# GpSimd issues a tile's two late modulation loads ahead of the sum of the tile's key rotation

## The chip, the cores and the metric

The kernel runs on the 8 cores of one Trainium2 chip, one sample of the batch to a core, with no traffic between the cores. The time is that of the slowest core, in microseconds (us). One execution was also profiled; every row shown here is from its slowest core, core 3, unless another core is named.

## The reference

A diffusion backbone of two layers over 2048 latent tokens and 256 context tokens, with 1024 channels. Every layer starts by turning a conditioning vector into six vectors per stream:

```
def adaln(cvec, w_mod, b_mod):
    m = jax.nn.silu(cvec) @ w_mod + b_mod
    return m.reshape(cvec.shape[0], 6, D_MODEL)
...
hl = modulate(rmsnorm(lat, norm1[l]), m_lat[:, 0], m_lat[:, 1])
zl = hl @ w_in[l]
kl, vl = kv_heads(zl[..., OFF_K:OFF_SC], k_gain)
```

The first two of the six (shift and scale) are needed for the first norm of a layer, the other four only after the attention. The projection `zl` feeds keys and values, a short convolution, a 2-D Fourier mixing and a pooling; the keys are normalised and rotated (`apply_rope`: `xr * cos + rot * sin`). Gated sums, an output projection and a gated feed-forward part with a convolution follow.

## The kernel before, in words

Tokens lie along the free axis in five tiles: tile 0 is the context (256 columns), tiles 1 to 4 are latent (512 columns each). Five programs, one for each engine, are written out by hand, and each engine runs its own in order; semaphores join them. There is no scheduler: the order of the source is the order on the chip.

The modulation of layer 0 is computed in 24 blocks of 256 columns of `w_mod`. A block is 32 weight tiles against two columns (`mod_block`, on TensorE), and its weights, 512 KB as they lie in SBUF, come by a load that GpSimd issues (`load_mod`). All weights of this kind go through `ring`, a buffer of four slots. Blocks 0 to 7 (shift and scale) are done while the input is turned in; the first four slots are then given to two blocks of the input projection (`win` 0 and 1, which stay there for the key, value and Fourier products of all tiles, slots 0 and 1) and to the modulation blocks from 8 on, which take turns in the other two: even blocks in slot 2, odd ones in slot 3. So the load of block b may go out when the matmuls of block b-2 are done.

The stretch of the change is the one in which keys, values and Fourier columns are made, tile after tile. The programs there:

- TensorE (`kvf`): for tile t the key product, the value product, for t above 0 modulation block 7+2t, the two Fourier products, then the head: a sum of squares (`hss`) and, for t above 0, the rotation product (`hrot`). Behind `kvf`, modulation block 8+2t. So tile 1 has block 9 in its middle and block 10 behind it.
- ScalarE: `shift1` of tile t+1 (the normed tile gets its shift, L1147), then `kvf` of tile t: the squares of the keys (`hsq`, L1154), copies out of PSUM, the norm factor.
- VectorE: `scale1` of tile t+2 (eight multiplications of 128x512, L1375) stands behind the key head of tile t and behind the read-out of the modulation block that follows it (`modT`, L1342). The head is `y` (L1384), `t1` (L1390), `t2` (L1393, needs `hrot`), and the final product into `KTt` (L1400), which waits for GpSimd.
- GpSimd (`rotate`, L1701): the sum `t1 + t2` of the rotation, and the loads (`load`, L1688).
- SyncE issues other loads on a queue of its own, the matrices `dftl` of the Fourier stage among them (L1850), through three buffers.

Behind the five tiles comes the Fourier stage along the tokens, then the convolution, with `win` 2 and up.

Of the kernel before, what the change touches and what calls it, by code (L numbers as in the profile page):

```python
# [205 lines left out]
class Book:  # L206
# [10 lines left out]
    def up(self, sem, *names, frees=(), step=1):  # L217
        n = self.level.get(sem.name, 0) + step
        self.level[sem.name] = n
        for k in names:  # L220
            self.stands[k] = (sem.name, n)
        for k in frees:
            self.ends.setdefault(k, []).append((sem.name, n))
        return sem, step

    def at(self, *name):
        return [self.first.stands[name]] if self.first else []
# [280 lines left out]
def build_once(first):  # L508
# [24 lines left out]
    with contextlib.ExitStack() as es:  # L533
# [65 lines left out]
        def tf_at(name, W=512):  # L599
            return tf[:, tfp.slot[name], 0:W]  # L600
# [1081 lines left out]
        def gpsimd_program(e):  # L1682
            pool = Queue(e, sems)

            def load(name, src, n=2048):

                pool.wait_ge(free(*ringp.prior[name]))
                e.dma_start(out=ring_at(name)[:, 0:n], in_=src).then_inc(*up(ring_in[ringp.slot[name]], name, step=16))  # L1688

            def load_mod(l, blk):  # L1690
                load(("wmod", l, blk), wmod_d[l, blk].rearrange("p k c -> p (k c)"))

            def load_in(l, i):
                load(("win", l, i), win_d[l, i].rearrange("p k c -> p (k c)"))

            def rotate(h):
                W = CW[h[3]]
                if h[3] > 0:
                    t1 = tf_at(("t1", h), W)
                    pool.wait_ge(at("t1", h), at("t2", h))  # L1700
                    e.tensor_tensor(t1, t1, tf_at(("t2", h), W), ALU.add).then_inc(*up(rot_done, ("t12", h), frees=[("t2", h)]))  # L1701
# [13 lines left out]
            for l in range(DEPTH):  # L1715
# [2 lines left out]
                    load_mod(0, 8)  # L1718
                    load_mod(0, 9)
                for ti in range(5):  # L1720
                    rotate(("k", l, 0, ti))
                    for blk in range(8 + 2 * ti, 10 + 2 * ti) if l == 0 and ti else []:
                        load_mod(0, blk)
                for i in range(2, 8):
                    load_in(l, i)
                    for blk in {3: [18, 19, 20], 4: [21, 22], 5: [23]}.get(i, []) if l == 0 else []:
                        load_mod(0, blk)
# [162 lines left out]
        with nc.Block() as block:  # L1890
            @block.tensor
            def _(e):
                tensor_program(e)

            @block.scalar
            def _(e):
                scalar_program(e)

            @block.vector
            def _(e):  # L1900
                vector_program(e)

            @block.gpsimd
            def _(e):
                gpsimd_program(e)

            @block.sync
            def _(e):
                sync_program(e)
# [27 lines left out]
```

## Time and profile before

| | us |
|---|---|
| median of 3 runs | 2974.92 (2973.24 to 2975.59) |
| the profiled execution, its own time | 2971.92 |
| its span on the slowest core (core 3) | 2970.3 |
| its spans on all cores | 2958.1 to 2970.3 |
| TensorE busy | 2695.0 (91% of the span) |
| VectorE, ScalarE, GpSimd busy | 1832.8, 1466.0, 469.2 |
| granted clock of TensorE, mean (1.0 is 2.4 GHz) | 0.970 |

A row of a timeline reads: start, busy time, engine, line, operation, output and inputs, count, and in brackets the idle time of the engine before it with what ended it. A row of the waits reads: engine, what waited, for whom, us in total, number of times, the longest. The chain of waits is followed back from the last instruction; each piece has a start, a length, and the engine or transfer that it was spent on ("issue" is time in which nothing shown was waited for). A row of windows gives the stretch, its length, the busy time of PE, PEld (weight loads of TensorE), DVE, ACT and POOL with counts, then TensorE's granted clock (0.5 is 1.2 GHz), the busy share of the 16 DMA engines and GB/s.

### The profile page before, as it was taken

Reading aid. Unit: us, or ns where it says so; the run is one execution under the profiler, and the core shown is the slowest. Engines: PE = TensorE matmul, PEld = TensorE weight load, DVE = VectorE, ACT = ScalarE, POOL = GpSimd, SP = SyncE. Lnnn points to the kernel's source line nnn. Section 1 sums busy time; section 2 is a strip of 40 time slices with the busy share of each in tenths; the row PEclk is TensorE's granted clock in tenths of the full one; section 3 lists DMA queues with packets and bytes.
Section 4 is the critical chain, followed back from the end, with each engine's and each line's share of the span. In section 5 each row is a group of like instructions: output and inputs, shape, how many; then the busy total and the mean of one; then the engine's idle time right before and its main releaser. Section 6 shows DMA issues by size and latency. Waiting matters only on the chain.

```text
span 2970.3 us, 44258 instructions; the slowest of 8 cores (2958.1 to 2970.3 us)
## 1 busy us (share of the span) xinstructions
PE 2695.0 (91%) x14156; PEld 1222.0 (41%) x14156; DVE 1832.8 (62%) x2473; ACT 1466.0 (49%) x2128; POOL 469.2 (16%) x507
## 2 busy tenths in 40 slices
PE   4578999989999989999987789999999998999996
PEld 3335333235455435554543352222444433444443
DVE  0514555555446679888897235555445568888897
ACT  5523999942222753332227349999322265333235
POOL 0100111123343300000000001111343330000000
PEclk8789999989999999999998999999999999999998
DMA  9344233022121031221210300000221213122203
GB/s 220 61 109 75 51 61 54 8 41 38 27 45 27 15 57 29 44 36 17 36 29 15 88 18 9 4 4 15 45 45 27 45 21 55 18 43 43 43 15 114
DMA packets 44158, 129.86 MB, mean 44 GB/s; under 512 B 4384, under 2 KB 5536, under 8 KB 43936
## 3 DMA queue, kind: packets, MB, share of 16 engines
q0 software_dynamic: 31264, 94.52, 18.8%
q1 hardware_dynamic: 12672, 32.50, 3.4%
q8 instruction: 124, 2.03, 0.3%
q14 instruction: 98, 0.80, 0.1%
HBM read 213.12 MB, written 8.39 MB: 75 GB/s over the span
## 4 chain that ended last, share of the span: by engine, by line
PE 81%; ACT 6%; DVE 5%; DMA 4%; issue 3%; POOL 0%; DVEq 0%; ACTq 0%; SPq 0%; POOLq 0%
PE ps L737 80%; DMA big<-x 2%; ACT mreg L1256 2%; DVE tf L1538 1%; DMA mreg<-dftl 1%; DMA ring<-wmod 1%; ACT hT L1126 1%; ACT hT L1147 1%; PE ps L1100 1%; ACT hT L1273 1%; ACT mreg L1126 0%; PE ps L825 0%; ACT L1130 0%; DVE rs L1545 0%; DVE KTt L1652 0%
## 5 line engine op out<-in xcount | busy, mean ns | idle before, releaser
L737 PE MATMUL ps<-hT,ring 128*128 128x512 bf16 (+1 forms) x6416 | 1438.9, 369 | 26.9 <-ACT hT L1273 10.3
L737 PEld LDWEIGHTS ps<-hT,ring 128*128 128x128 bf16 x6416 | 627.0, 98 | 716.8 <-issue 52.3
L1256 ACT ACTIVATE mreg<-ps 128x1024 bf16<-128x1024 f32 (+1 forms) x584 | 561.6, 1024 | 56.6 <-PE ps L737 46.8
L1266 ACT ACTIVATE tb<-ps 128x512 bf16<-128x512 f32 (+1 forms) x288 | 164.4, 572 | 485.0 <-PE ps L737 472.8
L1159 ACT ACTIVATE pbuf<-ps 128x512 bf16<-128x512 f32 (+1 forms) x396 | 218.5, 569 | 358.2 <-PE ps L737 275.4
L737 PE MATMUL ps<-mreg,VA 128*128 128x512 bf16 (+1 forms) x1168 | 359.0, 385 | 32.6 <-DVE tf L1538 32.2
L1422 DVE SCALAR_TENSOR_TENSOR latT<-ps,vecs,latT 128x512 f32<-128x512 f32 x384 | 281.9, 747 | 83.8 <-PE ps L737 83.1
L1584 DVE TENSOR_TENSOR tf<-ps,tb 128x512 f32<-128x512 f32 (+1 forms) x216 | 142.9, 662 | 281.5 <-ACT tb L1266 115.2
L737 PE MATMUL ps<-big,KTt 64*128 64x512 bf16 (+1 forms) x1168 | 229.0, 387 | 35.6 <-ACT mreg L1256 27.6
L737 PE MATMUL ps<-big,mreg 128*128 128x512 bf16 (+1 forms) x864 | 228.7, 374 | 23.6 <-DVE big L1658 23.1
L1762 POOL TENSOR_TENSOR rs<-rs,tf 128x512 f32<-128x512 f32 (+1 forms) x144 | 173.5, 1205 | 385.7 <-DVE tf L1584 384.9
L1296 ACT ACTIVATE big<-big 128x1280 bf16<-128x1280 bf16 (+1 forms) x88 | 97.7, 1111 | 261.4 <-DVE big L1652 261.3
L737 PE MATMUL ps<-big,VA 128*128 128x512 bf16 (+1 forms) x720 | 197.0, 366 | 0.2 <-DVE big L1658 0.2
L1575 DVE SCALAR_TENSOR_TENSOR latT<-ps,vecs,latT 128x512 f32<-128x512 f32 x256 | 172.0, 743 | 0.3 <-PE ps L737 0.2
L737 PEld LDWEIGHTS ps<-big,KTt 64*128 64x128 bf16 x1168 | 59.4, 93 | 250.0 <-issue 248.7
L737 PE MATMUL ps<-big,cbt 128*128 128x512 bf16 (+1 forms) x608 | 160.5, 368 | 0.3 <-DVE tf L1538 0.3
L737 PEld LDWEIGHTS ps<-mreg,VA 128*128 128x128 bf16 x1168 | 69.2, 97 | 176.1 <-issue 175.6
L1342 DVE TENSOR_SCALAR modT<-ps,smalls_sb 128x2 f32<-128x2 f32 x96 | 16.6, 215 | 192.4 <-PE ps L737 192.1
L737 PEld LDWEIGHTS ps<-big,mreg 128*128 128x128 bf16 x864 | 85.3, 99 | 119.2 <-issue 29.1
L1159 ACT ACTIVATE big<-ps 128x512 bf16<-128x512 f32 (+3 forms) x145 | 71.2, 537 | 115.8 <-PE ps L737 75.8
L1647 DVE SCALAR_TENSOR_TENSOR big<-pbuf,smalls_sb,big 128x1281 bf16<-128x1281 bf16 (+1 forms) x88 | 118.9, 1351 | 7.7
L1647 DVE SCALAR_TENSOR_TENSOR KTt<-pbuf,smalls_sb,KTt 128x1281 bf16<-128x1281 bf16 (+1 forms) x88 | 118.6, 1348 | 4.6
(119 smaller groups left out, 2648.9 us busy)
## 6 DMA issues: line engine op xcount, KB each, us to landing
ring<-wmod POOLq DMA_DIRECT2D x48, 512.0 KB, 5.4
ring<-win POOLq DMA_DIRECT2D x48, 512.0 KB, 7.6
ring<-wup POOLq DMA_DIRECT2D x44, 512.0 KB, 6.2
big<-x SPq DMA_DIRECT2D x4, 2048.0 KB, 20.2
mreg<-dftl SPq DMA_DIRECT2D x32, 256.0 KB, 3.0
out<-hT SPq DMA_DIRECT2D x4, 2048.0 KB, 7.6
mreg<-wdn POOLq DMA_DIRECT2D x24, 256.0 KB, 7.0
cbt<-wbr POOLq DMA_DIRECT2D x16, 320.0 KB, 9.2
```

What stands on the lines that cost most here:

```text
L737: ins = e.matmul(out, a, b, start=start and i == 0, stop=stop and i == n - 1)
L1100: ins = e.transpose(bk[:, s * 128:(s + 1) * 128], t[:, s * 128:(s + 1) * 128], identf[:, :])
L1126: e.activation(out=sq_at(n, W), in_=resid(ti, k), func=AF.Square).then_inc(*up(sq_done, n))
L1159: e.activation(out=out, in_=in_, func=AF.Identity, **kw).then_inc(*up(evac_done, name, frees=[pname]))
L1256: e.activation(out=mh2_at(n)[:, :, 0:W], in_=ps[:, b0:b0 + 2, 0:W], func=AF.Exp, scale=0.125).then_inc(*up(exp_done, n, frees=[("s", l, pi ...
L1266: e.activation(out=tb_at(n, CW[ti]), in_=bank("g", l, c, ti, i)[:, 0:CW[ti]], func=AF.Sigmoid).then_inc(*up(gate_done, n, frees=[("g", l, ...
L1296: e.activation(out=hid(j)[:, c], in_=hid(j)[:, c], func=AF.Silu).then_inc(*up(silu_done, ("sl", l, j, p)))
L1422: e.scalar_tensor_tensor(r, bank("dp", l, g, ti, dch)[:, 0:CW[ti]], vecs[:, l, 0 if ti else 1, 5, dch:dch + 1], r, ALU.mult, ALU.add).then ...
L1575: e.scalar_tensor_tensor(r, bank("ob", l, c, ti, dch)[:, 0:CW[ti]], vecs[:, l, s, 2, dch:dch + 1], r, ALU.mult, ALU.add).then_inc(*up(res_ ...
L1584: e.tensor_tensor(out, bank("bo", l, c, ti, i)[:, 0:W], tb_at(("gt", l, c, ti, i), W), ALU.mult).then_inc(*up(mul_done, ("gb", l, c, ti, i ...
L1647: e.scalar_tensor_tensor(dst[:, a1:b], u[:, a1 - 1:b - 1], smalls[:, o:o + 1], dst[:, a1:b], ALU.mult, ALU.add).then_inc(*up(conv_done, (" ...
L1762: e.tensor_tensor(acc, acc, t2, ALU.add).then_inc(*up(sum_done, ("ga", l, c, ti, i), frees=[("t2", l, c, ti, i)]))
```

## The change

In GpSimd's program the sum of the rotation and the two loads of the tile change places, for tiles 1 to 4 of layer 0. Layer 1 has no such loads there, and tile 0 has neither loads nor a sum in this loop.

```
                 for ti in range(5):
-                    rotate(("k", l, 0, ti))
                     for blk in range(8 + 2 * ti, 10 + 2 * ti) if l == 0 and ti else []:
                         load_mod(0, blk)
+                    rotate(("k", l, 0, ti))
                 for i in range(2, 8):
                     load_in(l, i)
```

Nothing moves on the other four engines. On GpSimd, at the start of the stretch (the `wmod` rows are loads of modulation blocks, two to a pair; L1701 is the sum), there stood before:

```order
L1688 DMA ring<-win 128x2048 [waits acc_done] x2
L1708 DMA bdpm_bf<-bdpm 128x256
L1688 DMA ring<-wmod 128x2048 [waits acc_done] x2
L1701 TENSOR_TENSOR tf<-tf 128x512 [waits head_done]
L1688 DMA ring<-wmod 128x2048 [waits acc_done] x2
L1701 TENSOR_TENSOR tf<-tf 128x512 [waits head_done]
```

and now:

```order
L1688 DMA ring<-win 128x2048 [waits acc_done] x2
L1708 DMA bdpm_bf<-bdpm 128x256
L1688 DMA ring<-wmod 128x2048 [waits acc_done] x4
L1701 TENSOR_TENSOR tf<-tf 128x512 [waits head_done]
L1688 DMA ring<-wmod 128x2048 [waits acc_done] x2
L1701 TENSOR_TENSOR tf<-tf 128x512 [waits head_done]
```

Blocks 8 and 9 went out ahead of the first sum; now 10 and 11 do too. Each load still waits for its slot (`acc_done` is the count that TensorE raises), but no longer for the sum, which waits for VectorE (`head_done`).

At the end of the stretch, in the same program, there stood before (the last pair is blocks 16 and 17, the `win` rows are blocks 2 and 3 of the input projection, the three `wmod` behind them blocks 18 to 20):

```order
L1701 TENSOR_TENSOR tf<-tf 128x512 [waits head_done]
L1688 DMA ring<-wmod 128x2048 [waits acc_done] x2
L1688 DMA ring<-win 128x2048
L1688 DMA ring<-win 128x2048 [waits acc_done]
L1688 DMA ring<-wmod 128x2048 [waits acc_done] x3
```

and now:

```order
L1688 DMA ring<-wmod 128x2048 [waits acc_done] x2
L1701 TENSOR_TENSOR tf<-tf 128x512 [waits head_done]
L1688 DMA ring<-win 128x2048
L1688 DMA ring<-win 128x2048 [waits acc_done]
L1688 DMA ring<-wmod 128x2048 [waits acc_done] x3
```

The last sum now stands between blocks 16 and 17 and the two `win` loads; the `win` loads keep their place behind it.

On TensorE the order of tile 1 and of the first products of tile 2 is the same in both kernels (`scb` is the conditioning vector, so a `scb,ring` row is a modulation block; `tb,cbt` rows are `hss` and `hrot`):

```order
L737 MATMUL ps<-hT,ring 128x512 [waits vec_done,evac_done]
L737 MATMUL ps<-ring,hT 128x128 [waits rstd_done]
L737 MATMUL ps<-scb,ring 128x2 [waits head_done,ring_in3]
L737 MATMUL ps<-hT,ring 128x512 [waits evac_done]
L737 MATMUL ps<-tb,cbt 128x512 [waits evac_done,sq_done]
L737 MATMUL ps<-tb,cbt 128x512 [waits rstd_done,head_done]
L737 MATMUL ps<-scb,ring 128x2 [waits vec_done,ring_in2]
L737 MATMUL ps<-hT,ring 128x512 [waits evac_done]
```

Nothing moved here: block 9 (`ring_in3`, slot 3) stands ahead of the Fourier products, block 10 (`ring_in2`, slot 2) right behind `hrot`.

## Rows read from the trace of the kernel before

**Rows 1.** Spans and mean granted clock by core, two of eight.
```profile
core 3: 2970.3 us, clock 0.970
core 5: 2970.0 us, clock 0.969
```
**Rows 2.** Waits on core 3 from 80 to 215 us.
```profile
POOL tf L1701 <- DVE tf L1393: 75.8, 4, 24.4
...
PE ps L737 <- DMA ring<-wmod: 35.6, 4, 9.5
```
**Rows 3.** The same wait on core 5, from 95 to 172 us.
```profile
PE ps L737 <- DMA ring<-wmod: 32.8, 4, 9.1
```
**Rows 4.** The chain of waits, core 3: start, length, what.
```profile
98.89 0.59 ACT tb L1154
...
101.94 0.49 POOL tf L1701
...
103.14 7.08 DMA ring<-wmod
...
161.47 6.80 DMA ring<-wmod
```
**Rows 5.** Timeline of GpSimd behind the fourth sum.
```profile
162.56 1.09 POOL L1688 DMA_DIRECT2D ring<-win  x2
```
**Rows 6.** Timeline of TensorE, 90 to 169 us.
```profile
90.70 0.54 PE L737 MATMUL ps<-scb,ring 128*128 128x2 bf16 x16
91.10 1.89 PE L737 MATMUL ps<-hT,ring 128*128 128x512 bf16 x8
...
94.61 0.54 PE L737 MATMUL ps<-scb,ring 128*128 128x2 bf16 x16
...
99.61 0.38 PE L737 MATMUL ps<-tb,cbt 128*128 128x512 bf16 x1 [0.98 <-ACT tb L1154]
100.47 0.38 PE L737 MATMUL ps<-tb,cbt 128*128 128x512 bf16 x1 [0.48 <-DVE tb L1384]
...
120.92 0.59 PE L737 MATMUL ps<-tb,cbt 128*128 128x512 bf16 x2
...
168.40 0.57 PE L737 MATMUL ps<-scb,ring 128*128 128x2 bf16 x16 [9.09 <-DMA ring<-wmod]
```
**Rows 7.** Timeline of VectorE, 103 to 117 us.
```profile
103.36 0.69 DVE L1400 TENSOR_TENSOR KTt<-tf,rs 128x512 bf16<-128x512 f32 x1 [1.58 <-POOL tf L1701]
111.04 0.34 DVE L1342 TENSOR_SCALAR modT<-ps,smalls_sb 128x2 f32<-128x2 f32 x2 [6.98 <-PE ps L737]
111.30 5.38 DVE L1375 SCALAR_TENSOR_TENSOR big<-latT,vecs,pbuf 128x512 f32<-128x512 f32 x8
```
**Rows 8.** Timeline of ScalarE, 112 to 118 us.
```profile
112.14 5.36 ACT L1147 ACTIVATE hT<-big,vecs 128x512 bf16<-128x512 f32 x8 [9.85 <-DVE big L1375]
117.41 0.58 ACT L1154 ACTIVATE tb<-ps 128x512 bf16<-128x512 f32 x1
```
**Rows 9.** Windows: busy PE, PEld, DVE, ACT, POOL, then clock, DMA share, GB/s.
```profile
91.00:101.00 10.00, 8.38 (x84) 4.72 (x80) 7.79 (x16) 8.37 (x17) 0.00 (x0) 1.00 0.01 2
110.30:121.60 11.30, 11.15 (x90) 6.59 (x90) 7.44 (x14) 7.42 (x13) 0.00 (x0) 0.73 0.18 35
168.40:182.30 13.90, 10.23 (x70) 6.46 (x70) 0.36 (x3) 6.29 (x13) 0.53 (x1) 0.75 1.02 196
203.00:290.00 87.00, 83.29 (x738) 54.33 (x737) 33.09 (x63) 33.44 (x69) 6.20 (x12) 1.00 0.40 75
```
**Rows 10.** Timeline of VectorE and GpSimd in the feed-forward part.
```profile
1091.55 1.55 DVE L1647 SCALAR_TENSOR_TENSOR KTt<-pbuf,smalls_sb,KTt 128x1281 bf16<-128x1281 bf16 x1
1092.62 0.53 POOL L1688 DMA_DIRECT2D ring<-wup  x1 [15.03 <-PE ps L737]
```
**Rows 11.** Five loads into `ring` issued from 158 to 170 us, issue to landing.
```profile
DMA to landing us min/median/max: 6.8/12.4/15.6
```
**Rows 12.** Timeline of SyncE's queue: first of the Fourier loads behind the stretch.
```profile
171.34 0.33 SPq L1850 DMA_DIRECT2D mreg<-dftl  x1
```

More of the change, by code:

```diff
@@ L1720, in gpsimd_program @@
                 for ti in range(5):
-                    rotate(("k", l, 0, ti))
                     for blk in range(8 + 2 * ti, 10 + 2 * ti) if l == 0 and ti else []:
                         load_mod(0, blk)
+                    rotate(("k", l, 0, ti))
                 for i in range(2, 8):
```

## The prediction

> **What bounds the kernel now.** I read the spans by core first: cores 3 and 5 end within 0.3 us of each other [rows 1], so a gain counts only as far as both have it. The page has TensorE 91% busy, so I looked for its idle time in the stretch of the change. The waits give it: from 80 to 215 us TensorE stands 35.6 us, four times, up to 9.5 us, for a load of modulation weights, and GpSimd stands 75.8 us, four times, for VectorE's `t2` [rows 2]. Core 5 has the first wait with 32.8 us [rows 3]. The chain of waits joins them: the sum starts at 101.94, the load behind it goes out at 103.14 and takes 7.08 us on the chain [rows 4]; TensorE gets the block's weights at last and goes on with the next tile. So the load is late because it stands in GpSimd's queue behind a sum with which it has nothing to do. Its slot was free long before: block 8 ended at 90.70 + 0.54 = 91.24, block 9 at 94.61 + 0.54 = 95.15 [rows 6], and GpSimd was idle for 24.4 us ahead of the first sum [rows 2].
>
> **What moves.** Eight loads (blocks 10 to 17) go past four sums. No instruction is added or removed, and no load waits for more than before. Each pair takes 2 x 0.55 us to issue (1.09 for two [rows 5]), and the sum now stands behind it. That costs nothing if both slots are free before VectorE has `t2`; the later slot is that of the block in the tile's middle. In tile 1 it is free at 95.15 and the sum starts at 101.94, so there are 6.8 us for 1.1 us of issuing. Without this cover the issuing would delay each sum by 1.1 us, 4.4 in all.
>
> **The new course, step by step.** Durations are those of rows, and the first fixed point is `hsq` of tile 1 at 98.89 [rows 4], which nothing that moves comes ahead of.
>
> 1. *Block 10.* `hrot` of tile 1 ends at 100.47 + 0.38 = 100.85 [rows 6]. The load goes out at 91.3 and takes 7.1 us to land (the 7.08 of the chain [rows 4]), so it is there at 98.4. The block starts at 100.85, the 9.5 us wait is gone. Block 11's load leaves at 95.2, lands by 102.3, or some us later as it shares the engines with block 10's; it is wanted one `kvf` start (0.40) and 94.61 - 91.10 = 3.51 us [rows 6] after 100.85, at 104.8.
> 2. *What is late next.* VectorE has finished tile 1's keys at 103.36 + 0.69 = 104.05, reads block 10 out, and starts `scale1` of tile 3 0.26 us later, at 104.3 (111.04 to 111.30 [rows 7]). ScalarE starts `shift1` 0.84 us after that (111.30 to 112.14) and takes the next `hsq` 5.27 us later (112.14 to 117.41 [rows 7, 8]): at 110.4. From `hsq` to `hsq` that is 11.5 us. This loop through ScalarE, VectorE and GpSimd's sum becomes the bound of the stretch.
> 3. *TensorE in tile 2.* The products from key to Fourier took 91.10 to 98.63 (99.61 less 0.98 idle), 7.5 us at clock 1.00 [rows 6, 9]. From 101.25 they end at 108.8, before 110.4: TensorE now waits about 2 us for `hsq`. Block 12 follows `hsq` by what block 10 would have in tile 1, 100.85 - 98.89 = 1.96: at 112.4. Its load leaves behind tile 1's sum at 103.14, is there at 110.2: 2 us to spare.
> 4. *Tile 3* the same: `hsq` at 121.9, block 14 at 123.9, its load from 114.65, there at 121.8.
> 5. *Tile 4* has no `scale1` ahead of its head. Products 124.3 to 131.8, `hss` and `hrot` 0.59 [rows 6]: 132.4. Block 16's load leaves behind tile 3's sum, at 121.9 + 3.05 + 1.20 = 126.15 (101.94 - 98.89 and 103.14 - 101.94 [rows 4]), and takes 6.8 to 7.1 [rows 4]: 133.0 to 133.3. I take 133.1, with 0.7 us of waiting left.
>
> Block 16 starts at 168.40 now [rows 6], so the stretch ends **35.3 us** earlier.
>
> **Behind the stretch.** The `win` loads go out at 162.56 [rows 5], 5.8 us ahead of block 16. Now the fourth sum follows `hrot` of tile 4 and they leave at about 134.5, 1.4 us behind block 16: 7.2 us later as seen from there. The first Fourier load leaves 171.34 - 168.40 = 2.9 us behind block 16 [rows 12], and in that stretch the DMA engines are full already (share 1.02 [rows 9]). Bounds: upwards the `win` loads, up to 15.6 us from issue to landing [rows 11], share the engines with the Fourier loads 7.2 us longer, +7.2. Downwards, the loads of blocks 16 and 17, which left at 161.47, right ahead of the `win` loads [rows 4], are landed by then, and TensorE, 10.23 us busy at clock 0.75 [rows 9], would want 7.7 at 1.0: -2.5. So the `win` loads are later, but two loads that stood ahead of them are out of their way; I take +1, nearest to no change. `win` 2 and 3 are wanted in the convolution stage, the dense stretch from 203 on [rows 9], some 34 us behind block 16, and are covered. From there TensorE is dense (83.29 of 87 us [rows 9]) and carries the shift to the end.
>
> **Sum.** 2971.92 (the profiled execution: span 2970.3 and 1.6 around it) - 35.3 + 1 = 2937.6 for core 3. Core 5 had 2.8 us less of the wait and 0.3 less span, so it becomes the slowest, 2.5 above: 2940.1. The median of the runs shown is 3.0 above the profiled execution, which would give 2943. I forecast **2940**, by the profiled one.
>
> **A shared path.** In the feed-forward part GpSimd issued a load of this kind in 0.53 us at 1092.62, inside a VectorE operation on two SBUF operands that ran from 1091.55 to 1093.10 [rows 10]; the loads here would fall into `scale1`, which has two such operands. The Trainium skill (GPSIMD Engine Reference, Key points) says that GpSimd shares its SBUF interfaces with VectorE and contends with its instructions that have two SBUF inputs; by that rule the early issues would be held up, and the time would be the 2951 of the third rival below; by the row it is 2940, and the measured row decides.
>
> **Rivals.**
>
> - *The clock stays low (12%).* After the pauses TensorE ran the products at a granted clock of 0.73, 11.15 us busy where tile 1 took 8.38 at 1.00 [rows 9]. I count on 1.00 as the pauses shrink from 9 us to 2. If they still pull it down, a tile of TensorE takes 2.8 us more. Of this the 2 us of waiting in tiles 2 and 3 cover most, tile 4 covers nothing: 0.8 + 0.8 + 2.8 = 4.4, time 2944.4. For it: the fall of clock after each pause; against: 0.98 and 0.48 us of pause left the clock at 1.00.
> - *The change doesn't do what it says (3%).* If the loads wait on the slots until after the sums, nothing moves: 2972 to 2975. Against: the slots' ends above.
> - *The loads land late (10%).* If the issue of blocks 13 and 15 is held until `scale1` ends, 5.3 us after 104.3 and after 115.8, and the load takes the 12.4 us of the crowded stretch [rows 11], block 13 has its weights at 122 where it wants them at 116.3: 5.7 us in each of two tiles, some 11: 2951.
> - *Slower (2%).* The pauses were rests for the clock. If TensorE's granted clock behind block 16 fell, all of 2970.3 - 168.40 = 2801.9 us could stretch: 0.01 of clock out of 0.970 [rows 1] is 28.9 us. With 32 us gained the change loses from a fall of 0.011 on; at 0.02 the time is 2940 + 57.8 = 2998. Against: 87 us with 83.29 of work at 1.00 right behind the stretch [rows 9], and the low values stand behind idle time.
>
> **How the numbers follow.** The forecast has 73%; its own range is 2934 to 2947, from the lower bound of the Fourier stage (-2.5) to the upper (+7.2). The low end is 2932, by what the rest of the Fourier stage may gain from the clock. The high end, 2952, takes in the first rival and the third. No change measurable means within 0.2%, 6 us, about what this kernel's runs can tell. Faster: 73 + 12 + 10 = 95%; same: 3%; slower: 2%.
>
> **What would show it.** In the profile after: the wait for the modulation load gone but for a fraction of a us at block 16; block 16 near 133; `hsq` of tiles 2, 3 and 4 near 110.4, 121.9 and earlier than the Fourier products of tile 4; clock near 1.00 from 101 to 132; `win` 2 issued near 134.5; the Fourier stage as long as before, 36 to 38 us. The forecast is wrong if the wait stays, if a wait for `hsq` much over 2 us stands in its place, or if the Fourier stage gives back over 7 us.

## The result

The changed kernel takes 2944.51 us (median of four runs; the three that the ratio rests on took 2942.82 to 2945.47), the kernel before 2974.08 us beside it: a ratio of 0.9898, 95% interval 0.9879 to 0.9918, so some 30 us less. Forecast were 2940, and 2932 to 2952 as the range. In some executions, of either kernel, the cores of one die show a mean granted clock of 0.81 to 0.95 and end later; the ratios leave these out, and of runs e5 and e7 below, whose profiles are such ones, only cores 0 to 3 are read.

Spans of the profiled execution (2943.55 us), three of eight cores:

```profile
core 0: 2942.0 us, clock 0.973
core 3: 2939.9 us, clock 0.974
core 5: 2932.6 us, clock 0.975
```

Core 0 is the slowest now, and core 5, which the forecast took for the slowest, the fastest [rows 1]. So that like stands beside like, the rows of after are from core 3, as those of before.

The waits, core 3, 80 to 215 us:

```profile
POOL tf L1701 <- DVE tf L1393: 22.3, 4, 7.2
PE ps L737 <- DMA mreg<-dftl: 12.2, 9, 6.0
...
PE ps L737 <- ACT tb L1154: 4.2, 3, 2.4
...
PE ps L737 <- DMA ring<-wmod: 1.2, 1, 1.2
```

TensorE's wait for modulation weights fell from 35.6 us, four times, to 1.2, once [rows 2]; on the other cores 0.9 to 1.0 is left, or nothing. In its place stand 4.2 us for `hsq`, three times. The wait for Fourier loads (`dftl`) was 6.0 in the same window before.

GpSimd's timeline, core 3:

```profile
91.55 0.53 POOL L1688 DMA_DIRECT2D ring<-wmod  x1 [14.46 <-PE ps L737]
95.46 0.53 POOL L1688 DMA_DIRECT2D ring<-wmod  x1 [3.38 <-PE ps L737]
101.73 1.26 POOL L1701 TENSOR_TENSOR tf<-tf 128x512 f32<-128x512 f32 x1 [5.74 <-DVE tf L1393]
...
105.49 0.53 POOL L1688 DMA_DIRECT2D ring<-wmod  x1 [1.98 <-PE ps L737]
...
118.67 0.53 POOL L1688 DMA_DIRECT2D ring<-wmod  x1 [3.64 <-PE ps L737]
...
134.06 1.10 POOL L1688 DMA_DIRECT2D ring<-win  x2
```

Blocks 10 and 11 leave as soon as blocks 8 and 9 are done, and the first sum starts 5.7 us after GpSimd is free again: the cover held. The `win` loads left at 162.56 [rows 5] and leave at 134.06.

TensorE's timeline, core 3 (block 10, `hss` of tile 2, key product of tile 3, `hss` of tile 3, block 16; a block is the 16 matmuls of such a row, not the 32 named further up):

```profile
100.49 0.54 PE L737 MATMUL ps<-scb,ring 128*128 128x2 bf16 x16
...
110.85 0.38 PE L737 MATMUL ps<-tb,cbt 128*128 128x512 bf16 x1 [2.44 <-ACT tb L1154]
...
112.41 2.79 PE L737 MATMUL ps<-hT,ring 128*128 128x512 bf16 x8
...
122.37 0.38 PE L737 MATMUL ps<-tb,cbt 128*128 128x512 bf16 x1 [0.78 <-ACT tb L1154]
...
133.05 0.54 PE L737 MATMUL ps<-scb,ring 128*128 128x2 bf16 x16 [1.15 <-DMA ring<-wmod]
```

Block 16 starts at 133.05 instead of 168.40 [rows 6], with a last wait of 1.15 us for its load. ScalarE shows the loop of step 2 (`shift1`, then `hsq` of tiles 2 and 3):

```profile
104.87 5.36 ACT L1147 ACTIVATE hT<-big,vecs 128x512 bf16<-128x512 f32 x8 [2.79 <-DVE big L1375]
110.13 0.58 ACT L1154 ACTIVATE tb<-ps 128x512 bf16<-128x512 f32 x1
...
121.65 0.58 ACT L1154 ACTIVATE tb<-ps 128x512 bf16<-128x512 f32 x1
```

From `hsq` to `hsq` it is 11.5 us. The clock, in windows of core 3 (columns as in rows 9):

```profile
101.00:109.00 8.00, 7.42 (x73) 4.34 (x70) 6.41 (x12) 5.12 (x9) 2.31 (x3) 1.00 0.66 98
...
114.00:116.10 2.10, 2.10 (x14) 1.40 (x13) 1.42 (x4) 0.00 (x0) 1.03 (x2) 0.50 0.44 125
...
122.00:132.40 10.40, 8.97 (x92) 5.26 (x92) 5.09 (x11) 5.66 (x13) 2.31 (x3) 1.00 0.67 100
```

It is at 2.4 GHz but for a piece from about 113.2 to 116.7, behind the pause of 2.44 us, where it is at 1.2. On the chain of waits, core 3, a Fourier load takes 13.96 us, where one took 10.00 before (in both it is the second of two that leave together; the expectations below call this piece the first Fourier load):

```profile
125.98 6.93 DMA ring<-wmod
...
135.83 13.96 DMA mreg<-dftl
```

The two ring loads that left last ahead of it, `win` 3 and block 18, core 3, with their times from issue to landing:

```profile
L1688 POOL DMA_DIRECT2D ring<-win x1: 536/536/536, 134.6 to 134.6; - x1
L1688 POOL DMA_DIRECT2D ring<-wmod x1: 548/548/548, 135.1 to 135.1; - x1
DMA to landing us min/median/max: 11.5/13.0/14.5
```

Block 18's load lands at 149.6 (it left at 135.15), and the Fourier load at 135.83 + 13.96 = 149.8. Before, block 18's load left at 169.51 and took 12.4 us, to 181.9, and the Fourier load landed at 172.20 + 10.00 = 182.2. In both kernels it is there when the ring has nothing left in flight.

Where the time came from, by the start of three operations of TensorE on each core (block 6, first Fourier product behind block 16, first product of the convolution stage), in us:

| | block 6 to Fourier stage | Fourier stage | from there to the end |
|---|---|---|---|
| before, 8 cores | 86.0 to 93.5, mean 89.8 | 32.2 to 36.3, mean 34.9 | 2765.0 to 2769.6, mean 2766.6 |
| change, 8 cores | 57.2 to 58.5, mean 57.7 | 36.8 to 39.4, mean 38.2 | 2763.9 to 2769.0, mean 2766.7 |
| core 3 | 93.5 to 58.5 | 36.3 to 38.5 | 2765.1 to 2767.9 |

The stretch gives 32.1 us on the mean, the Fourier stage takes 3.3 back, and behind it the means agree. Two executions of one program differ in these means: cores 0 to 3 have 38.3 us for the Fourier stage and 2767.3 behind it in this profile of the change, and 37.8 and 2769.0 in that of e5, which is the change again.

### The profile page after: what moved, and what is told of

Read it like the earlier page. It is cut to its first block, busy times and chain, and to the rows that moved or that the text cites. A ratio compares the mean times of both kernels' runs of the same rounds, so it can differ in the third digit from the quotient of the medians.

```text
span 2942.0 us, 44004 instructions; the slowest of 8 cores (2932.6 to 2942.0 us)
## 1 busy us (share of the span) xinstructions
PE 2670.3 (91%) x13902; PEld 1218.7 (41%) x14156; DVE 1832.5 (62%) x2473; ACT 1464.2 (50%) x2128; POOL 469.2 (16%) x507
## 4 chain that ended last, share of the span: by engine, by line
PE 76%; ACT 8%; DVE 7%; issue 4%; DMA 4%; POOL 1%; DVEq 0%; ACTq 0%; SPq 0%; POOLq 0%
PE ps L737 75%; ACT mreg L1256 4%; DMA big<-x 2%; DMA mreg<-dftl 2%; DVE tf L1538 1%; ACT hT L1147 1%; ACT hT L1126 1%; PE ps L1100 1%; DVE KTt L1652 1%; DVE big L1594 1%; DVE KTt L1647 0%; ACT hT L1273 0%; DVE big L1647 0%; ACT L1130 0%; PE ps L825 0%
## 5 line engine op out<-in xcount | busy, mean ns | idle before, releaser
L737 PE MATMUL ps<-mreg,VA 128*128 128x512 bf16 (+1 forms) x1119 | 347.0, 384 | 40.0 <-DVE tf L1538 33.1
L737 PE MATMUL ps<-big,KTt 64*128 64x512 bf16 (+1 forms) x1168 | 228.5, 386 | 37.1 <-ACT mreg L1256 27.9
L1647 DVE SCALAR_TENSOR_TENSOR KTt<-pbuf,smalls_sb,KTt 128x1281 bf16<-128x1281 bf16 (+1 forms) x88 | 118.6, 1348 | 4.6
L1652 DVE SCALAR_TENSOR_TENSOR KTt<-pbuf,smalls_sb,KTt 128x1281 bf16<-128x1281 bf16 (+1 forms) x88 | 118.8, 1350 | 3.7
```

Source lines behind the costliest of these rows:

```text
L737: ins = e.matmul(out, a, b, start=start and i == 0, stop=stop and i == n - 1)
L1647: e.scalar_tensor_tensor(dst[:, a1:b], u[:, a1 - 1:b - 1], smalls[:, o:o + 1], dst[:, a1:b], ALU.mult, ALU.add).then_inc(*up(conv_done, (" ...
L1652: e.scalar_tensor_tensor(dst[:, z0:b - 1], u[:, z0 + 1:b], smalls[:, o + 2:o + 3], dst[:, z0:b - 1], ALU.mult, ALU.add).then_inc(*up(conv_ ...
```

## The experiments

All edits are against the changed kernel; "the Fourier stage" and "the stretch" are measured as in the table, as means of the cores.

**e1: only the even load moves.**

```
-                    for blk in range(8 + 2 * ti, 10 + 2 * ti) if l == 0 and ti else []:
-                        load_mod(0, blk)
+                    if l == 0 and ti:
+                        load_mod(0, 8 + 2 * ti)
                     rotate(("k", l, 0, ti))
+                    if l == 0 and ti:
+                        load_mod(0, 9 + 2 * ti)
```

> Only the even one of a tile's two loads (blocks 10, 12, 14, 16) stands ahead of the sum; the odd one (11, 13, 15, 17) is back behind it. Theory (both had to move, as the odd block stands in the middle of the next tile's products): block 11's load leaves at about 103.9, lands near 111, and is wanted at 104.8, so TensorE waits for modulation loads again, three times 3 to 6 us (blocks 11, 13, 15), and its clock falls behind them; some 11 to 16 us of the change's gain are lost, time 2955 to 2961. Rival (the wait shown before was for the even blocks alone, so the even loads carry the gain): no such wait, time 2943 to 2946.

2957.99 us, 0.9945 of the kernel before (0.9927 to 0.9963): about half of the gain. TensorE's timeline (core 2, blocks 11, 13 and 15):

```profile
109.75 0.57 PE L737 MATMUL ps<-scb,ring 128*128 128x2 bf16 x16 [5.80 <-DMA ring<-wmod]
...
126.88 0.57 PE L737 MATMUL ps<-scb,ring 128*128 128x2 bf16 x16 [5.96 <-DMA ring<-wmod]
...
142.41 0.54 PE L737 MATMUL ps<-scb,ring 128*128 128x2 bf16 x16 [4.39 <-DMA ring<-wmod]
```

The wait is back, three times, 16.2 us on this core and 11.1 at least on the others. So it moves to the odd blocks when only the even ones are early: the theory holds, the rival falls. The stretch takes 69.8 us instead of 57.7.

**e2: no ring load beside the Fourier loads.**

```
+                if l == 0:
+                    pool.wait_ge(at("fa", 0, 1, 1))
                 for i in range(2, 8):
                     load_in(l, i)
```

> The order of the change, but win 2 and 3 and block 18 of layer 0 go out only when the last product of the Fourier stage is done, so nothing of the ring is in flight beside the Fourier loads. Theory (the three ring loads hold up the first Fourier loads): the first Fourier load, 14.0 to 14.6 us on the chain in the change and 10.0 before, falls to about 3 us, the Fourier stage from its first product to the convolution's first would be 28 to 31 us instead of 38, and the convolution then waits some 7 us for win 2; time within 3 us of the change. Rival (the Fourier loads are slow by themselves or wait for something else): the first one stays at 10 to 14 us, and the time rises by the whole wait for win 2, 7 us or more.

One look, 2950.3 us. The second Fourier load of core 3 (its issue now stands in line 1852), which is the one that took 13.96 us in the change:

```profile
L1852 SPq DMA_DIRECT2D mreg<-dftl x1: 328/328/328, 138.6 to 138.6; - x1
DMA to landing us min/median/max: 2.9/2.9/2.9
```

The chain of waits of core 3, a Fourier load first, then `win` 2:

```profile
143.63 2.78 DMA mreg<-dftl
...
168.47 7.33 DMA ring<-win
```

The load takes 2.9 us instead of 13.96. The first piece on the chain, 2.78 us, is the third Fourier load, which took 9.9 in the change. The Fourier stage is 37.1 us, of which 6.0 are the wait for `win` 2 that the edit makes: 31.1 without it, against 38.2. So the ring loads cost 7.1 us there, and the theory holds on the cause. The time is another matter: it was to lie within 3 us of the change and is 5.8 above its median, and 4.8 above the longest of the three runs that the ratio rests on. Behind the pause of 7.23 us the first products of the convolution took 9.96 us on core 3, where they take 7.95 before and in the change, as the granted clock was 0.50 there from 176 to 180 us. From there to the end it is 2770.3 on the mean, 3.6 us longer; this is some 2 of it, and the rest is about what executions of one program differ by.

**e3: `win` 2 and 3 ahead of the last sum.**

```
+                    if l == 0 and ti == 4:
+                        load_in(l, 2)
+                        load_in(l, 3)
                     rotate(("k", l, 0, ti))
                 for i in range(2, 8):
-                    load_in(l, i)
+                    if l or i > 3:
+                        load_in(l, i)
```

> The order of the change, with win 2 and 3 also ahead of the sum of tile 4, so that they go out near 129 and 132 instead of 134.5. Theory (their late start is what lengthened the Fourier stage): the first Fourier load falls from 14 to about 10 us, the Fourier stage from 38 to 35 to 36 us, time 2 to 3 us below the change. Rival (all bytes share the engines, whichever goes first; what counts is block 18's load): the first Fourier load stays at 13 to 14 us, the stage at 38, and the time does not move.

One look, 2945.72 us. The Fourier load falls from 13.96 to 12.56 us on core 3, where about 10 was expected, and the Fourier stage to 36.8 us, by 1.4 where 2 to 3 were expected. That step is not clear of what executions differ by: e4, which moves no load, has 37.1. The time shows nothing of it. GpSimd's timeline, core 3:

```profile
130.97 0.54 POOL L1688 DMA_DIRECT2D ring<-win  x1
133.92 0.53 POOL L1688 DMA_DIRECT2D ring<-win  x1 [2.41 <-PE ps L737]
134.76 1.26 POOL L1701 TENSOR_TENSOR tf<-tf 128x512 f32<-128x512 f32 x1 [0.31 <-DVE tf L1393]
```

Only `win` 2 gets early; `win` 3 waits 2.41 us for its slot, which the last Fourier product of tile 4 frees, and leaves less than 1 us ahead of the sum. Neither theory had this; the step is too small to tell them apart.

**e4: the squares leave the loop.**

```
                     for ti in range(5):
+                        if ti > 2:
+                            head("k", l, 0, ti - 1, ("kp", l, ti - 1))
                         shift1(l, ti)
                         if ti:
-                            kvf(l, ti - 1)
+                            kvf(l, ti - 1, ti > 2)
```

(`kvf` leaves the squares out when the last argument is true.)

> The order of the change, and ScalarE squares the keys of tiles 2 and 3 ahead of the shift of the next tile, not behind it. Theory (step 2 of the prediction: the loop from hsq through VectorE, the sum, scale1 and shift1 back to hsq sets the pace, 11.5 us a tile): hsq leaves the loop, y waits only for scale1, the rotation product of tiles 2 and 3 comes 1.2 to 1.3 us earlier each, block 16 starts near 130.5 instead of 133.1, time 2 to 3 us below the change. Rival (TensorE or the modulation loads set the pace, and hsq is late by chance): block 16 stays at 132.5 to 133.5, a wait for the load or for hT in the place of the one for hsq.

One look, 2940.66 us. The stretch takes 54.6 us on the mean, 3.2 less than in the change, on all cores (54.4 to 54.8). TensorE's timeline, core 0 (`hss` and `hrot` of tile 2, key product of tile 3, block 16):

```profile
108.89 0.38 PE L737 MATMUL ps<-tb,cbt 128*128 128x512 bf16 x1
111.10 0.38 PE L737 MATMUL ps<-tb,cbt 128*128 128x512 bf16 x1 [1.84 <-DVE tb L1387]
...
111.74 1.89 PE L737 MATMUL ps<-hT,ring 128*128 128x512 bf16 x8
...
130.08 0.54 PE L737 MATMUL ps<-scb,ring 128*128 128x2 bf16 x16 [0.17 <-DMA ring<-wmod]
```

The wait for `hsq` is gone, one of 1.84 us for `y` stands where both stood, and block 16 starts at 130.08. That the loop is what paces the stretch is shown. The key product of tile 3 runs in 1.89 us, where the change has 2.79 on core 3 and 3.50 on core 0: the clock did not fall here, nor on any other core of this run. A window of core 0 (columns as in rows 9):

```profile
112.40:116.10 3.70, 3.62 (x56) 2.87 (x56) 2.11 (x6) 2.17 (x4) 1.80 (x2) 1.00 0.46 89
```

**e7: block 18's load behind the Fourier stage**, and **e8: that and e3 together.**

```
                     for blk in {3: [18, 19, 20], 4: [21, 22], 5: [23]}.get(i, []) if l == 0 else []:
+                        if blk == 18:
+                            pool.wait_ge(at("fa", 0, 1, 1))
                         load_mod(0, blk)
```

> The change with block 18's load only behind the Fourier stage; win 2 and 3 leave where the change has them. Theory (all three ring loads stand ahead of the first Fourier loads, about 3.2 us of the engines each): the first Fourier load falls from 14 to 10 to 11 us, the Fourier stage from 38 to about 35 us. Rival (only the two loads issued first hold it up, as block 18's leaves with the first Fourier load): the first Fourier load stays at 13 to 14 us, the stage within 1 us of the change's.

> The change with win 2 and 3 ahead of the sum of tile 4 and block 18's load behind the Fourier stage, ScalarE as in the change. Theory (ring loads in flight when the first Fourier loads leave are what they wait for): the first Fourier load at 6 to 8 us, the Fourier stage at 33 to 35 us, mean of the cores. Rival (the two edits each give 1 to 2 us and do not add): 36 to 37 us.

In e7 the Fourier stage takes 35.2 us on cores 0 to 3, where these cores have 38.3 in the change and 37.8 in e5. The Fourier load, the second of the two, takes 9.2 to 11.6 us, where they have 12.5 to 14.6 in the change; the theory had 10 to 11. Block 18's load counts although it leaves only 0.2 us ahead of the first Fourier load in the change. In e8 the stage takes 34.4 us on the mean of all cores, 3.8 less than the change and within the expected 33 to 35. Whether the two edits add is not shown, as that of e3 alone is not clear of the scatter. The Fourier load still takes 7.4 to 9.7 us, over the expected 6 to 8. By elimination the remaining 3.3 us to e2's 31.1 go to the `win` loads, which cannot leave earlier than their slots; no run moves these alone. The time of e8 was 2941.27 us, one look.

**e5 and e6: the change again, and all three edits (e3, e4, e7).**

> The change as it is, timed once more in five rounds beside the kernel before and the next run. Both theories: 2942 to 2946, 28 to 32 us below the kernel before.

> The change with the squares of tiles 2 and 3 ahead of the next shift, win 2 and 3 ahead of the sum of tile 4, and block 18's load only behind the Fourier stage. Theory (three separate terms that add: 3 us in the stretch, as the squares alone gave, and 3 to 5 us of the 7 us that the ring loads cost in the Fourier stage): stretch from block 6 to the Fourier stage 54.5 us, Fourier stage 33 to 35 us, time 6 to 8 us below the change, 2936 to 2939. Rival (what is gained before the convolution stage is given back behind it, as the remaining cores' spread of 2764 to 2773 us there decides): the two stages shorten, the time stays within 3 us of the change.

e5: 0.9904 of the kernel before (0.9887 to 0.9921), 2943.55 to 2945.06 us. e6: 0.9885 (0.9866 to 0.9904), 2937.73 to 2939.3 us, 5.7 below e5 by the medians of these, a little less than the 6 to 8 expected. The stretch takes 54.8 us, the Fourier stage 34.5, so 6.6 us are gained on the mean core, and 1.6 are lost in the scatter behind. The intervals against the kernel before overlap; that e6 is faster than the change rests on the times beside each other on one chip, which don't overlap, and on the stages. It is the fastest version tried.

The profile of e5 shows one thing more of the change. On cores 1 and 3 the clock falls as above, behind the first pause for `hsq`, in the products of tile 3. Cores 0 and 2 keep the key product of tile 3 at 1.89 us and fall behind the second pause, in tile 4. TensorE's timeline, core 0 (`hss` of tile 3, key product of tile 4):

```profile
122.25 0.38 PE L737 MATMUL ps<-tb,cbt 128*128 128x512 bf16 x1 [2.44 <-ACT tb L1154]
...
123.83 3.42 PE L737 MATMUL ps<-hT,ring 128*128 128x512 bf16 x8
```

The stretch takes 58.9 and 58.8 us on cores 0 and 2, and 57.0 on cores 1 and 3.

## Why the forecast came out as it did

- *The cause.* As the forecast had it: the loads were late because of their place behind the sum, and e1 shows that the wait follows the loads. On core 3 all four waits went but for 1.15 us (forecast: 0.7).
- *The course in the stretch.* Block 16 was forecast for 133.1 and starts at 133.05; `hsq` of tiles 2 and 3 for 110.4 and 121.9, measured 110.13 and 121.65; the new wait for `hsq` for about 2 us, measured 2.44 and 0.78. e4 shows the loop to be the pace. From `hsq` of tile 1 to block 16 core 3 gained 35.1 us. The waits for weights give 34.4, and the key and value products of tiles 2 to 4, which ran partly at 1.2 GHz behind the old pauses, take 13.2 us instead of 18.4; the new waits for `hsq` and `y` in tiles 2 and 3 take 4.3 back. So the clock's recovery, which the forecast does not count by itself, pays for the loop.
- *The clock.* The forecast counted on 1.00 throughout; from 101 to 132 us it is 0.94 on core 3. It fell behind the 2.44 us pause: the key product of tile 3 took 2.79 us where tile 2's takes 1.89, and the value product 2.75 where it takes 1.95. That is the first rival in one tile out of three, on all eight cores of this profile, and the wait for `hsq` of tile 3 hid it, 0.78 us instead of 2.44. That it fell in tile 3 was luck. In e5, the same program, it fell in tile 4 on two of four cores, where no wait hides it, and their stretch is 1.8 to 1.9 us longer; the rival had 2.8 for tile 4.
- *The Fourier stage.* The term that was mis-sized: forecast +1, measured +2.2 on core 3 and +3.3 on the mean of the cores, inside its bounds of -2.5 and +7.2. (Around the forecast's 2940.1 these bounds give 2936.6 to 2946.3, not 2934 to 2947; 2934 is the lower one for core 3.) I argued that the loads of blocks 16 and 17, out of the way, make up for `win` loads that are later. They do in part: the `win` loads of core 3 take 7.4 and 11.5 us to land, where they took 12.9 and 15.6. Counted from block 16 they leave 6.9 us later, but land 1.3 and 2.8 us later, and block 18's load behind them 3.1. To the Fourier loads the two were no obstacle before: they left at 161.47 and 162.0, took 6.8 and 9.5 us, and had landed by 171.5, 0.2 us behind the issue of the first Fourier load at 171.34 [rows 12]. What counts is how long the ring still has loads in flight from that issue on: to 181.9 before, 10.6 us; from 135.34 to 149.6 now, 14.3 us. That the ring loads are the cause is shown by e2 (7.1 us less without them), e7 and e8.
- *The slowest core.* Wrong. I took core 5 for the slowest, since it had 2.8 us less of the wait. But the stretch, 86.0 to 93.5 us before, is 57.2 to 58.5 on all cores now: a core that waited less did not gain less from where it stood, since the length that is left is set by the loop. Core 5's stretch went from 90.7 to 57.2, and its start, 77.1 for block 6 in one execution and 74.8 in the other, moves more than that. The forecast has core 3 end 34.3 us earlier, and it ended 30.4 earlier: 1.2 of the 3.9 missed are the Fourier stage, and 2.8 lie behind it, where the mean of the cores did not move. Core 0 ended 2.1 us behind core 3. The 2.5 us put on for core 5 made up for part of both, so that 2940 came as near as it did is in part luck.
- *The shared path.* GpSimd's issues at 105.49 and 118.67 (blocks 13 and 15), inside `scale1`, took 0.53 us, as at 1092.62 [rows 10], and TensorE does not wait for either block. The Trainium skill (GPSIMD Engine Reference, Key points) has GpSimd contend with VectorE's instructions with two SBUF inputs; no sign of it is seen in the issue of these loads, and the third rival falls.
- *The base.* The forecast was made from the profiled execution, 3.0 us below the median of the runs; 2943 from the median would have been nearer to the 2944.51 measured. Nothing of the fourth rival is seen: the granted clock over the whole rose from 0.970 to 0.974 on core 3.

## What to carry to other kernels

In a queue that runs in order, a load belongs right behind the release of its buffer, not behind arithmetic that happens to stand there: look for an engine that is idle ahead of a compute instruction while another waits for the load behind it. Move every load that the next tile wants, or the wait moves to the one left behind (e1). Then ask what else shares the DMA engines at the place where the saved time ends: loads that had been hidden under the pause now go out beside the next stage's own (e2, e7).

## What the runs showed of the hardware

A load of 256 KB by SyncE takes 2.9 us from its issue when GpSimd has nothing in flight (e2, core 3), and 13.96 when three loads of 512 KB by GpSimd left in the 1.8 us ahead of it (the change, core 3). It landed 0.2 us behind the last of those three; without that last one it took 9.2 to 11.6 us on four cores (e7). The Trainium skill (DMA: Bandwidth & Descriptors, Issuing engines are not separate DMA queues) says that DMAs started by ScalarE, SyncE or GpSimd run on the same 16 DMA engines and interleave; the runs agree that they share them. How the shares come about no run here shows.

TensorE's granted clock fell to 1.2 GHz behind a pause of 2.43 or 2.44 us, with 0.55 us more shortly after, on all eight cores in the profile of the change. In e5 it fell behind the first such pause on cores 1 and 3, and on cores 0 and 2 only behind the second. Behind pauses of 1.74 to 1.85 us at the same place of the program it stayed at 2.4 GHz, on all eight cores of e4 and of e6. What decides between the two no run here shows.
